# RWKV layer of a hybrid encoder trunk: the two second low-rank rate products as float16 halves instead of float32

## The chip, the cores and the metric

The kernel runs on one core of one Trainium2 chip. The metric is the time of one execution in device microseconds (us); lower is better. Engines: PE (TensorE, matrix products), DVE (VectorE), ACT (ScalarE), POOL (GpSimd) and SP (SyncE, which here issues the DMAs). They run side by side, each its own instructions in order, and wait for one another at semaphores.

## The reference, cut to what matters

A sequence of 528 positions (16 learned ones and 512 given), 1024 wide, passes two layers in float32. Each layer is a half-step feed-forward, a token mixer and a second half-step feed-forward. The mixer of the first layer is RWKV-7, and the change is inside it:

```python
xx = jnp.pad(h, ((0, 0), (1, 0), (0, 0)))[:, :-1] - h
xm = h[:, :, None, :] + xx[:, :, None, :] * mix            # six mixtures: r k v w a g
r, k, v = (three products of 1024 x 1024)
w_log = -jax.nn.softplus(-(w0 + jnp.tanh(xw @ w1) @ w2)) - 0.5   # w1 1024 x 64, w2 64 x 1024
decay = jnp.exp(-jnp.exp(w_log))
a = jax.nn.sigmoid(a0 + (xa @ a1) @ a2)                          # a1 1024 x 64, a2 64 x 1024
g = jax.nn.sigmoid(xg @ g1) @ g2                                 # g1 1024 x 160, g2 160 x 1024
...                                                              # the recurrence over the positions, by head
```

The products with `w2` and `a2`, each of a 64-wide input with 1024 outputs for 528 positions, are the "second low-rank products" or rate products.

## The kernel before

Features lie on the partitions, positions along the free dimension; the 1024 features are eight tiles k = 0..7 of 128. Large products are made of float16 halves: a weight is scaled by 64 and split on ACT into its high half (`split_hi`, L258) and on DVE into the rest (`split_lo`, L264); inputs are split likewise, and a product is the sum of three matmuls: high by high, high by rest, rest by high (`products`, L289). The rate products are the exception here: float32 weights and float32 inputs go into the matmul directly (`rate_product`, L1287), for tile k two matmuls, one for each half of 264 positions (`ALL`), each of 64 rows by 128 columns.

The RWKV part is written out by hand as one list per engine, in the order k, v, "lora", r, chunks. What matters here:

- The v stage (`v_pe`, `v_act`, `v_dve`). ACT ends it with the square root of the key norms (`root`, L1257), DVE with `evict` (L1130) of the last v tile and `split_lo` of the first r weights.
- The lora stage (`lora_pe`, `lora_act`, `lora_dve`). PE makes the first low-rank products of w and a (64 columns each) into banks 6 and 7, then four tiles of the first gate product; behind each of these four it makes two rate products of w (k = 0 and 1, then 2 and 3, and so on). Meanwhile ACT and DVE prepare the inputs of the gate product: `g_prev` (ACT, L999), `g_sum` (DVE, L1003), `g_high` (ACT, L1008), `g_rest` (DVE, L1012), eight of each. Then ACT makes `t_w` = tanh (L1338), DVE `t_a` (L1364), and both go through a loop of four rounds, two k in each, for the r inputs: two `r_prev` (ACT), two `r_sum` and two `r_rest` (DVE), two `r_high` (ACT) and, at the end of each round, two `rate` (ACT, L1294: sigmoid of the rate product plus its bias). Two pairs of banks take turns, so product k waits until `rate` k - 2 has read.
- The r stage (`r_pe`, `r_act`, `r_dve`). PE waits for `rate` w6, then makes sixteen tiles of 24 matmuls. Inside the first, ahead of its step 4, stands rate product a0, and behind each of the first seven tiles one of a1..a7, which waits for `rate` a of the tile before; behind the later ones stand the eight `spread_heads` products (L313). DVE works at the decays' running sums (L1447), the evictions, the weight splits and, once `spread_heads` starts, `rates` (L1436 to L1442).
- Then comes the chunk recurrence, whose first operands wait for `rates` 7.

`t_w`, `t_a`, `w2_sb` and `a2_sb` lie in the storage of `h`, which is spilled to memory meanwhile; w uses partitions 0 to 63, a partitions 64 to 127. The weight buffers `stage` and `split` are 2816 columns wide, of which the RWKV weights use 2048.

The waits ahead of the first w rate product:

```python
if k == 0:
    e.wait_ge(s_w2, 32)
    e.wait_ge(lo_act.sem, lo_act.count("tanh"))
    e.wait_ge(freed, l_at + 1)        # set by DVE's t_a, L1364
if k >= 2:
    e.wait_ge(lo_act.sem, lo_act.count(f"w{k - 2}"))
rate_product(e, "w", k, rate_bank[k % 2])
```

Of the kernel before, what the change touches and what calls it, by code (L numbers as in the profile page):

```python
# [21 lines left out]
F16 = mybir.dt.float16  # L22
ALU = mybir.AluOpType
# [3 lines left out]
P = 128  # L27
# [4 lines left out]
L = META + SEQ  # L32
# [65 lines left out]
def build(nc, xT, vecs, consts, w_gu, w_down, w_rkv, w_l1, w_g1, w_w2, w_a2, w_g2, w_out, w_q, w_k, w_v, b_v,  # L98
          w_o, rel_table, rel_hot, flip_rows, out):
    with ExitStack() as ctx:  # L100
# [195 lines left out]
        def halves(ap2, n):  # L296

            return ap2.rearrange("p (s t) -> p s t", s=2)
# [603 lines left out]
        a2_sb = hflat[HD:P, 1056:2080]  # L902
        t_w = hflat[0:HD, 2080:2608]
        t_a = hflat[HD:P, 2080:2608]
        g2_sb = hflat[:, 1056:3104].rearrange("p (m t) -> p m t", m=2)
        GLO = 160 - P

# [4 lines left out]
        def rwkv(T, T_out, ffn_before):  # L912
# [323 lines left out]
            def v_act(e):  # L1236
                e.wait_ge(km_lo[1], KT)
                e.wait_ge(done, k_end + 1)
                for j in pairs:
                    for z in range(2):  # L1240
                        wa_prev(e, 2 * j, z)
                    for z in range(2):
                        wa_prev(e, 2 * j + 1, z)
                        wa_high(e, 2 * j, z)
                    for z in range(2):
                        wa_high(e, 2 * j + 1, z)
                    split_hi(e, v_after[j])
                    if j == 0:
                        e.wait_ge(s_spill, 16)
                    for k in range(4 * j, 4 * j + 4):  # L1250
                        if k < KT:
                            if k >= 2:
                                e.wait_ge(d_pe.sem, d_pe.count(f"sum{k - 2}"))
                            e.activation(dq[:, k % 2], k_all[:, k, PAD:LP], ACT.Square, scale=v("k_k", k)).then_inc(
                                d_act.sem, d_act.step(f"sq{k}"))
                e.wait_ge(d_pe.sem, d_pe.count(f"sum{KT - 1}"))
                e.activation(halves(norms, n), psum[0:HEADS, 6:8, 0:n], ACT.Sqrt).then_inc(  # L1257
                    d_act.sem, d_act.step("root"))

            def v_dve(e):  # L1260
                e.wait_ge(v_lo, KT)
                e.memset(v_all[:, :, 0:PAD], 0.0).then_inc(padded.sem, padded.step("v"))
                for j in pairs:
                    for z in range(2):
                        wa_sum(e, 2 * j, z)
                    evict(e, v_at[j, 0], j, 0, v_all)
                    for z in range(2):
                        wa_sum(e, 2 * j + 1, z)
                    evict(e, v_at[j, 1], j, 1, v_all)
                    split_lo(e, v_after[j])  # L1270

            def v_pool(e):
                for k in each:
# [7 lines left out]

            rate_bank = [2 * ((g_at + 1) % 3), 6]

            def rate_product(e, q, k, b0):

                for b, (a, m) in enumerate(ALL):
                    last = e.matmul(psum[:, b0 + b, 0:m], (w2_sb if q == "w" else a2_sb)[:, k * P:(k + 1) * P],  # L1287
                                    (t_w if q == "w" else t_a)[:, a:a + m], start=True, stop=True)
                last.then_inc(lo_pe.sem, lo_pe.step(f"{q}{k}"))

            def rate(e, q, k, b0):
                e.wait_ge(lo_pe.sem, lo_pe.count(f"{q}{k}"))
                dst = (c_all if q == "w" else a_all)[:, k, PAD:LP]
                e.activation(halves(dst, n), psum[:, b0:b0 + 2, 0:n], ACT.Sigmoid,  # L1294
                             bias=v("w0" if q == "w" else "a0", k)).then_inc(lo_act.sem, lo_act.step(f"{q}{k}"))

            def lora_pe(e):
                e.wait_ge(w_lo, l_job.n + 1)
                e.wait_ge(wa_lo, 2 * KT)
                e.wait_ge(d_act.sem, d_act.count("root"))  # L1300
                for s, q in enumerate("wa"):
                    for b, (a, m) in enumerate(ALL):
                        last = products(e, psum[s * HD:(s + 1) * HD, 6 + b, 0:m],
                                        lambda wp, k: l_job.split[:, wp, k * P + s * HD:k * P + (s + 1) * HD],
                                        lambda xp, k: x_at[q][:, xp, k, a:a + m], KT)
                last.then_inc(done, 1)
                open_step(e, g_at, g_job)
                k = 0
                for s, (c0, c1) in enumerate([(0, P), (P, 160)]):
                    for b, (a, m) in enumerate(ALL):  # L1310
                        last = products(e, bank((g_at, l_at)[s], b)[0:c1 - c0, 0:m],
                                        lambda wp, k: g_job.split[:, wp, k * 160 + c0:k * 160 + c1],
                                        lambda xp, k: xa0[:, xp, k, a:a + m], KT,
                                        (lambda k: e.wait_ge(g_lo, k + 1)) if s == b == 0 else None)
                        if s == b == 1:
                            last.then_inc(done, 1)
                        for u in range(2):
                            if k == 0:
                                e.wait_ge(s_w2, 32)
                                e.wait_ge(lo_act.sem, lo_act.count("tanh"))  # L1320
                                e.wait_ge(freed, l_at + 1)
                            if k >= 2:
                                e.wait_ge(lo_act.sem, lo_act.count(f"w{k - 2}"))
                            rate_product(e, "w", k, rate_bank[k % 2])
                            k += 1

            def lora_act(e):
                e.wait_ge(wa_lo, 2 * KT)
                for k in range(4):
                    g_prev(e, k)  # L1330
                e.wait_ge(done, v_end + 1)
                for k in each:
                    g_high(e, k)
                    if 0 < k < 5:
                        g_prev(e, k + 3)
                e.wait_ge(done, l_at + 1)
                e.wait_ge(s_spill, 16)
                e.activation(t_w.rearrange("p (s t) -> p s t", s=2), psum[0:HD, 6:8, 0:n],  # L1338
                             ACT.Tanh, scale=1.0 / W_SCALE).then_inc(lo_act.sem, lo_act.step("tanh"))
                e.wait_ge(padded.sem, padded.count("c"))  # L1340
                for k in range(0, KT, 2):
                    for u in range(2):
                        r_prev(e, k + u)
                    for u in range(2):
                        r_high(e, k + u)
                    for u in range(2):
                        rate(e, "w", k + u, rate_bank[u])
                e.wait_ge(done, g_at + 1)
                e.activation(halves(sgate[:, 0], n), psum[:, 2 * (g_at % 3):2 * (g_at % 3) + 2, 0:n], ACT.Sigmoid,
                             scale=1.0 / W_SCALE).then_inc(lo_act.sem, lo_act.step("sg"))  # L1350
                e.wait_ge(s_clear, 1)
                e.activation(halves(sgate[0:GLO, 1], n), psum[0:GLO, 2 * (l_at % 3):2 * (l_at % 3) + 2, 0:n], ACT.Sigmoid,
                             scale=1.0 / W_SCALE).then_inc(lo_act.sem, lo_act.step("sg2"))

            def lora_dve(e):
                for k in range(4):
                    g_sum(e, k)
                for k in each:
                    g_rest(e, k)
                    if 0 < k < 5:  # L1360
                        g_sum(e, k + 3)
                e.wait_ge(done, l_at + 1)
                e.wait_ge(s_spill, 16)
                e.tensor_scalar(t_a.rearrange("p (s t) -> p s t", s=2), psum[HD:P, 6:8, 0:n],  # L1364
                                1.0 / W_SCALE, None, ALU.mult).then_inc(freed, 1)
                e.wait_ge(g_lo, KT)
                e.memset(c_all[:, :, 0:PAD], 0.0).then_inc(padded.sem, padded.step("c"))
                e.memset(a_all[:, :, 0:PAD], 0.0).then_inc(padded.sem, padded.step("a"))
                for k in range(0, KT, 2):
                    for u in range(2):  # L1370
                        r_sum(e, k + u)
                    for u in range(2):
                        r_rest(e, k + u)
                e.wait_ge(lo_act.sem, lo_act.count("sg2"))

                e.memset(eps[:, 2:3], 0.0).then_inc(freed, 1)
# [1544 lines left out]
```

## Time and profile before

| | |
|---|---|
| median of 3 runs | 2217.56 us (2212.68 to 2218.47) |
| profiled execution, its own time | 2215.72 us |
| its span (first to last instruction) | 2213.9 us |
| PE busy | 2128.2 us, 96% of the span |
| DVE busy | 1082.0 us, 49% |
| ACT busy | 810.4 us, 37% |
| POOL busy | 475.1 us, 21% |
| mean granted TensorE clock | 0.99 of full speed |

How to read it: an engine that is busy for nearly the whole span is not by that the bound of each stage; the chain of waits tells which engine the end of a stage hangs on. Matmuls are pipelined, so the duration shown for one (about 280 ns) is longer than its distance to the next (about 117 ns), and a row of n matmuls is best read by its total. The granted clock says at which of its two levels, 2.4 or 1.2 GHz, PE ran: 1.00 or 0.50.

### The profile page before, as it was taken

Reading aid. Unit: us, or ns where it says so; the run is one execution under the profiler, and the core shown is the slowest. Engines: PE = TensorE matmul, PEld = TensorE weight load, DVE = VectorE, ACT = ScalarE, POOL = GpSimd, SP = SyncE. Lnnn points to the kernel's source line nnn. Section 1 sums busy time; section 2 is a strip of 40 time slices with the busy share of each in tenths; the row PEclk is TensorE's granted clock in tenths of the full one; section 3 lists DMA queues with packets and bytes.
Section 4 is the critical chain, followed back from the end, with each engine's and each line's share of the span. In section 5 each row is a group of like instructions: output and inputs, shape, how many; then the busy total and the mean of one; then the engine's idle time right before and its main releaser. Section 6 shows DMA issues by size and latency. Waiting matters only on the chain.

```text
span 2213.9 us, 50941 instructions
## 1 busy us (share of the span) xinstructions
PE 2128.2 (96%) x22780; PEld 1837.6 (83%) x22780; DVE 1082.0 (49%) x1532; ACT 810.4 (37%) x1389; POOL 475.1 (21%) x597
## 2 busy tenths in 40 slices
PE   7999999999899998999999999999999889999997
PEld 6888888777799976788888888888888677888886
DVE  5433324857766656843342373333255648433323
ACT  4333322566233352543332253333232545333310
POOL 2111111440142224511110131111033415111112
PEclk9999999999999999999999999999999999999999
DMA  4322321321000012232232123233213112322311
GB/s 165 132 98 103 132 84 46 109 77 39 13 4 4 4 62 94 82 115 96 96 132 98 39 94 118 96 110 120 78 56 97 48 39 77 134 96 103 131 53 39
DMA packets 29098, 183.43 MB, mean 83 GB/s; under 512 B 3232, under 2 KB 8160, under 8 KB 9936
## 3 DMA queue, kind: packets, MB, share of 16 engines
q1 hardware_dynamic: 28032, 178.79, 23.0%
q8 instruction: 180, 2.95, 0.5%
q0 software_dynamic: 848, 1.37, 0.3%
q14 instruction: 38, 0.31, 0.0%
HBM read 174.31 MB, written 4.30 MB: 81 GB/s over the span
## 4 chain that ended last, share of the span: by engine, by line
PE 82%; DVE 12%; ACT 4%; issue 1%; POOL 1%; DMA 0%; SPq 0%; POOLq 0%; ACTq 0%; DVEq 0%
PE psum L289 69%; PE psum L1660 6%; DVE arena L357 2%; PE psum L1651 1%; DVE arena L405 1%; PE psum L383 1%; ACT arena L2598 1%; PE psum L1684 1%; DVE arena L395 1%; POOL arena L480 1%; PE psum L2389 1%; DVE split L264 1%; DVE arena L2669 1%; DVE arena L331 0%; DVE h L362 0%
## 5 line engine op out<-in xcount | busy, mean ns | idle before, releaser
L289 PE MATMUL psum<-x,split 128*128 128x256 f16 (+1 forms) x5568 | 637.4, 276 | 8.6 <-POOL x L424 7.1
L289 PEld LDWEIGHTS psum<-x,split 128*128 128x128 f16 x5568 | 542.9, 98 | 99.0 <-issue 14.3
L289 PE MATMUL psum<-x,split_more 128*128 128x256 f16 (+1 forms) x2496 | 286.4, 276 | 3.7 <-POOL x L424 2.2
L739 POOL TENSOR_TENSOR arena<-arena 128x256 f16<-128x256 f32 (+1 forms) x176 | 120.5, 685 | 787.3 <-ACT arena L576 787.3
L289 PE MATMUL psum<-x,arena 128*128 128x256 f16 (+2 forms) x2448 | 281.9, 276 | 5.0 <-POOL x L991 3.5
L289 PEld LDWEIGHTS psum<-x,split_more 128*128 128x128 f16 x2496 | 244.0, 98 | 40.7 <-issue 3.6
L289 PEld LDWEIGHTS psum<-x,arena 128*128 128x128 f16 (+1 forms) x2448 | 240.0, 98 | 41.6 <-POOL x L991 5.6
L264 DVE SCALAR_TENSOR_TENSOR split<-stage,split 128x2048 f16<-128x2048 f32 (+1 forms) x77 | 189.9, 2466 | 157.5 <-ACT split L258 157.5
L289 PE MATMUL psum<-arena,split 128*128 128x256 f16 (+1 forms) x2304 | 260.9, 275 | 0.0
L289 PEld LDWEIGHTS psum<-arena,split 128*128 128x128 f16 x2304 | 225.1, 98 | 34.5 <-issue 2.2
L659 DVE SCALAR_TENSOR_TENSOR arena<-psum,arena 128x256 f32<-128x256 f32 (+1 forms) x176 | 75.5, 429 | 312.0 <-ACT arena L570 307.4
L570 ACT ACTIVATE arena<-psum 128x256 f32<-128x256 f32 (+1 forms) x176 | 68.3, 388 | 373.5 <-PE psum L289 373.4
L469 ACT ACTIVATE arena<-arena 128x272 f32<-128x272 f32 (+1 forms) x96 | 38.8, 419 | 359.5 <-DVE arena L456 339.6
L258 ACT ACTIVATE split<-stage 128x2048 f16<-128x2048 f32 (+1 forms) x77 | 156.2, 2028 | 27.1 <-PE psum L289 25.4
L456 DVE TENSOR_SCALAR arena<-psum 128x272 f32<-128x272 f32 (+1 forms) x80 | 33.3, 428 | 249.6 <-PE psum L289 249.6
L576 ACT ACTIVATE arena<-arena 128x256 f16<-128x256 f32 (+1 forms) x176 | 74.1, 421 | 194.2 <-DVE arena L664 194.2
L289 PE MATMUL psum<-arena,split_more 128*128 128x256 f16 (+3 forms) x1248 | 143.5, 275 | 0.3
L480 POOL TENSOR_TENSOR arena<-arena 128x272 f32<-128x272 f32 (+1 forms) x84 | 65.9, 784 | 348.5 <-ACT arena L469 345.4
L289 PEld LDWEIGHTS psum<-arena,split_more 128*128 128x128 f16 (+1 forms) x1248 | 121.2, 98 | 21.1 <-issue 2.6
L289 PE MATMUL psum<-arena 128*128 128x256 f16 (+2 forms) x1200 | 136.7, 275 | 0.0
L289 PEld LDWEIGHTS psum<-arena 128*128 128x128 f16 (+1 forms) x1200 | 117.8, 98 | 16.9 <-POOL arena L1012 0.3
L264 DVE SCALAR_TENSOR_TENSOR split_more<-stage,split_more 128x2048 f16<-128x2048 f32 (+2 forms) x36 | 88.8, 2467 | 80.7 <-ACT split_more L258 80.7
(221 smaller groups left out, 2506.8 us busy)
## 6 DMA issues: line engine op xcount, KB each, us to landing
stage<-in_w_gu SPq DMA_DIRECT2D x88, 1024.0 KB, 4.9
stage<-in_w_down SPq DMA_DIRECT2D x32, 1408.0 KB, 6.1
stage<-in_w_rkv SPq DMA_DIRECT2D x12, 1024.0 KB, 4.9
stage<-in_w_out SPq DMA_DIRECT2D x4, 1024.0 KB, 5.1
stage<-in_w_q SPq DMA_DIRECT2D x4, 1024.0 KB, 4.8
stage<-in_w_o SPq DMA_DIRECT2D x4, 1024.0 KB, 5.9
h_spill<-h SPq DMA_DIRECT2D x1, 2112.0 KB, 12.0
out<-h SPq DMA_DIRECT2D x8, 256.0 KB, 2.1
```

Source lines behind the costliest of these rows:

```text
L258: act.activation(job.split[:, 0, 0:job.cols], stage[:, job.u, 0:job.cols], ACT.Copy, scale=W_SCALE).then_inc(w_hi, 1)
L264: dve.scalar_tensor_tensor(out=job.split[:, 1, 0:job.cols], in0=stage[:, job.u, 0:job.cols], scalar=W_SCALE, in1=job.split[:, 0, 0:job.col ...
L289: last = pe.matmul(o, wt(wp, k), xs(xp, k), start=(k == 0 and wp == 0 and xp == 0), stop=(k == tiles - 1 and wp == 1))
L357: dve.scalar_tensor_tensor(out=tmp[:, k % 4, 0:n], in0=mix_out[:, k, a:a + n], scalar=v("gain", T.post_gain + k), in1=rinv[:, a:a + n], op ...
L456: ins = dve.tensor_scalar(mix_out[:, m, a:a + n], bank(i, z)[:, 0:n], 1.0 / W_SCALE, None, ALU.mult)
L469: act.activation(osq[:, q % 2, 0:n], mix_out[:, m, a:a + n], ACT.Square).then_inc(out_sq, 1)
L480: pool.tensor_tensor(ssum[:, a:a + n], ssum[:, a:a + n], osq[:, q % 2, 0:n], ALU.add).then_inc(out_add, 1)
L570: e.activation(gate_s[:, no % 2, 0:n], bank(i)[:, 0:n], ACT.Sigmoid, scale=1.0 / W_SCALE).then_inc(gate_act, 1)
L576: e.activation(hid[s][:, 0, m, 0:n], hid32[:, no % 2, 0:n], ACT.Copy).then_inc(hid_hi, 1)
L659: e.scalar_tensor_tensor(out=gate_x[:, no % 2, 0:n], in0=bank(i)[:, 0:n], scalar=1.0 / W_SCALE ** 2, in1=gate_s[:, no % 2, 0:n], op0=ALU.m ...
L739: e.tensor_tensor(hid[s][:, 1, m, 0:n], hid32[:, no % 2, 0:n], hid[s][:, 0, m, 0:n], ALU.subtract).then_inc(hid_lo, 1)
L1660: last = e.matmul(o[p0:p0 + HD, q], a[p0:p0 + HD, 4 * f + q, 0:CH], b[p0:p0 + HD, 4 * f + q, 0:CH], start=(z == 0), stop=(z == len(terms) ...
```

## The change

The rate products of w and a are made from float16 halves. Their weights, scaled by 64, are split: the high half is written twice, on both sets of 64 partitions (`high2`), and the rest once (`low2`). The inputs are split too: for w the high half lies on partitions 0 to 63 and the rest on 64 to 127, for a the other way round (`t16`). One matmul of 128 rows then makes high weight by (high + rest) input, a second of 64 rows rest weight by high input. The sigmoid takes the scale 1/64. New semaphores order this, and `freed`, which `t_a` used to raise, is raised by a small memset behind the splits of the inputs.

```diff
+        high2 = {q: split[:, u, :, 2048:2560] for u, q in enumerate("wa")}
+        low2 = stage[:, 0, 2048:2560].bitcast(F16)
+        t16 = {q: stage[:, 1, a0:a0 + L // 2].bitcast(F16) for q, a0 in (("w", 2048), ("a", 2048 + L // 2))}
+        own = {"w": slice(0, HD), "a": slice(HD, P)}
+        other = {"w": slice(HD, P), "a": slice(0, HD)}
@@ v_act, its end
                 e.activation(halves(norms, n), psum[0:HEADS, 6:8, 0:n], ACT.Sqrt).then_inc(
                     d_act.sem, d_act.step("root"))
+                high_rates(e)
@@ v_dve, its end
                     split_lo(e, v_after[j])
+                rest_rates(e)
@@ new
+            def high_rates(e):
+                e.wait_ge(s_w2, 32)
+                for q, src in (("w", w2_sb), ("a", a2_sb)):
+                    for rows in (own[q], other[q]):
+                        ins = e.activation(high2[q][rows], src.rearrange("p (u n) -> p u n", u=2), ACT.Copy, scale=W_SCALE)
+                ins.then_inc(r2_act.sem, r2_act.step("hi"))
+
+            def rest_rates(e):
+                e.wait_ge(r2_act.sem, r2_act.count("hi"))
+                for q, src in (("w", w2_sb), ("a", a2_sb)):
+                    ins = e.scalar_tensor_tensor(out=low2[own[q]].rearrange("p (u n) -> p u n", u=2),
+                                                 in0=src.rearrange("p (u n) -> p u n", u=2), scalar=W_SCALE,
+                                                 in1=high2[q][own[q]], op0=ALU.mult, op1=ALU.subtract)
+                ins.then_inc(r2_dve.sem, r2_dve.step("lo"))
@@ rate_product
-                    last = e.matmul(psum[:, b0 + b, 0:m], (w2_sb if q == "w" else a2_sb)[:, k * P:(k + 1) * P],
-                                    (t_w if q == "w" else t_a)[:, a:a + m], start=True, stop=True)
+                    e.matmul(psum[:, b0 + b, 0:m], high2[q][:, k // 4, n0:n0 + P], t16[q][:, a:a + m], start=True, stop=False)
+                    last = e.matmul(psum[:, b0 + b, 0:m], low2[own[q], k * P:(k + 1) * P], t16[q][own[q], a:a + m],
+                                    start=False, stop=True)
@@ rate
-                e.activation(halves(dst, n), psum[:, b0:b0 + 2, 0:n], ACT.Sigmoid,
+                e.activation(halves(dst, n), psum[:, b0:b0 + 2, 0:n], ACT.Sigmoid, scale=1.0 / W_SCALE,
@@ lora_pe, ahead of the first w rate product
-                                e.wait_ge(s_w2, 32)
-                                e.wait_ge(lo_act.sem, lo_act.count("tanh"))
-                                e.wait_ge(freed, l_at + 1)
+                                e.wait_ge(r2_dve.sem, r2_dve.count("lo"))
+                                e.wait_ge(t_act.sem, t_act.count("w"))
+                                e.wait_ge(t_dve.sem, t_dve.count("w_lo"))
@@ lora_act, behind the tanh
+                e.wait_ge(lo_act.sem, lo_act.count("tanh"))
+                e.activation(t16["w"][own["w"]], t_w, ACT.Copy).then_inc(t_act.sem, t_act.step("w"))
@@ lora_dve, at t_a
-                                1.0 / W_SCALE, None, ALU.mult).then_inc(freed, 1)
+                                1.0 / W_SCALE, None, ALU.mult).then_inc(t_dve.sem, t_dve.step("a"))
+                e.wait_ge(t_dve.sem, t_dve.count("a"))
+                e.tensor_copy(t16["a"][own["a"]], t_a).then_inc(t_dve.sem, t_dve.step("a_hi"))
+                e.wait_ge(t_dve.sem, t_dve.count("a_hi"))
+                e.tensor_tensor(t16["a"][other["a"]], t_a, t16["a"][own["a"]], ALU.subtract).then_inc(
+                    t_dve.sem, t_dve.step("a_lo"))
+                e.wait_ge(t_act.sem, t_act.count("w"))
+                e.tensor_tensor(t16["w"][other["w"]], t_w, t16["w"][own["w"]], ALU.subtract).then_inc(
+                    t_dve.sem, t_dve.step("w_lo"))
+                e.wait_ge(t_dve.sem, t_dve.count("w_lo"))
+                e.memset(eps[:, 3:4], 0.0).then_inc(freed, 1)
```

## Rows read from the trace of the kernel before

**Rows 1.** The page, busy time of each engine.

```profile
PE 2128.2 (96%) x22780; PEld 1837.6 (83%) x22780; DVE 1082.0 (49%) x1532; ACT 810.4 (37%) x1389; POOL 475.1 (21%) x597
```

**Rows 2.** Chain that ended last, 495 to 586 us: start us, us, what.

```profile
495.41 2.20 DVE split L264
497.61 2.72 DVE arena L1003 x4
...
508.30 0.71 DVE h L1364
...
509.93 1.25 DVE h L1003 x2
...
525.16 0.60 ACT arena L1294
...
525.80 1.56 PE psum L289 x12
527.36 1.08 PE psum L1287 x4
...
585.52 0.77 DVE arena L1436
```

**Rows 3.** ACT in order of time, lora stage.

```profile
494.43 2.60 ACT L999 ACTIVATE arena<-arena,vec 128x528 f32<-128x528 f32 x4
...
507.11 1.28 ACT L1338 ACT_TABLE_LOAD   x1
508.40 0.60 ACT L1338 ACTIVATE h<-psum 64x528 f32<-64x528 f32 x1
...
517.14 1.27 ACT L1294 ACTIVATE arena<-psum,vec 128x528 f32<-128x528 f32 x2
```

**Rows 4.** Groups by line and form: count, busy us, mean ns, idle before.

```profile
L1008 ACT ACTIVATE x<-h 128x528 f16<-128x528 f32 x8 | 5.1, 643 | 1.1 <-DVE h L1003 0.9
L258 ACT ACTIVATE arena<-stage 128x1024 f16<-128x1024 f32 x1 | 1.0, 1041 | 0.0
L264 DVE SCALAR_TENSOR_TENSOR split<-stage,split 128x2048 f16<-128x2048 f32 x2 | 4.6, 2287 | 3.5 <-ACT split L258 3.5
L264 DVE SCALAR_TENSOR_TENSOR arena<-stage,arena 128x1024 f16<-128x1024 f32 x1 | 1.6, 1622 | 1.1 <-ACT arena L258 1.1
L1012 DVE TENSOR_TENSOR x<-h,x 128x528 f16<-128x528 f32 x8 | 5.5, 708 | 0.1
L1453 DVE TENSOR_SCALAR h<-h 16x528 f32<-16x528 f32 x1 | 0.4, 415 | 0.0
```

**Rows 5.** POOL in order of time, 494 to 600 us: start us, us, what, idle before.

```profile
585.60 0.95 POOL L1540 MEMSET h<- 128x1024 f32 x1 [90.47 <-PE psum L313]
```

**Rows 6.** PE in order of time, lora stage, and the first spread product.

```profile
505.14 3.69 PE L289 MATMUL psum<-arena,split_more 128*128 128x264 f16 x24
509.15 2.02 PE L1287 MATMUL psum<-h 64*128 64x264 f32 x8 [0.32 <-DVE h L1364]
511.10 2.87 PE L289 MATMUL psum<-arena,split_more 128*128 128x264 f16 x24
513.91 2.04 PE L1287 MATMUL psum<-h 64*128 64x264 f32 x8
...
557.02 1.15 PE L313 MATMUL psum<-h 16*128 16x264 f32 x4
```

**Rows 7.** Busy us of PE, PEld, DVE, ACT, POOL in the r stage; PEclk; DMA share, GB/s.

```profile
527.00:557.50 30.50, 30.50 (x218) 22.80 (x216) 21.94 (x19) 11.13 (x14) 0.00 (x0) 1.00 0.11 36
```

**Rows 8.** The page, costliest groups: count, busy us, mean ns, idle before.

```profile
L289 PEld LDWEIGHTS psum<-arena,split_more 128*128 128x128 f16 (+1 forms) x1248 | 121.2, 98 | 21.1 <-issue 2.6
```

**Rows 9.** The same columns, where the clock was lower and just before.

```profile
392.00:398.00 6.00, 3.68 (x14) 2.17 (x15) 3.72 (x5) 4.55 (x6) 2.82 (x4) 0.50 0.01 3
588.00:592.00 4.00, 0.60 (x10) 0.42 (x10) 3.58 (x7) 1.42 (x3) 0.00 (x0) 1.00 0.15 54
593.00:596.00 3.00, 3.00 (x32) 3.00 (x31) 2.06 (x4) 0.00 (x0) 0.86 (x1) 0.50 0.00 0
```

More of the change, by code:

```diff
@@ L1282, in rwkv @@
             rate_bank = [2 * ((g_at + 1) % 3), 6]
+            r2_act = Steps(sem("rate_weights_high"), ["hi"])
+            r2_dve = Steps(sem("rate_weights_rest"), ["lo"])
+            t_act = Steps(sem("rate_inputs_high"), ["w"])
+            t_dve = Steps(sem("rate_inputs_rest"), ["a", "a_hi", "a_lo", "w_lo"])
+            def high_rates(e):
[11 more added lines that the diff above has]
+                ins.then_inc(r2_dve.sem, r2_dve.step("lo"))
             def rate_product(e, q, k, b0):
+                n0 = (k % 4) * P
                 for b, (a, m) in enumerate(ALL):
-                    last = e.matmul(psum[:, b0 + b, 0:m], (w2_sb if q == "w" else a2_sb)[:, k * P:(k + 1) * P],
-                                    (t_w if q == "w" else t_a)[:, a:a + m], start=True, stop=True)
+                    e.matmul(psum[:, b0 + b, 0:m], high2[q][:, k // 4, n0:n0 + P], t16[q][:, a:a + m], start=True, stop=False)
+                    last = e.matmul(psum[:, b0 + b, 0:m], low2[own[q], k * P:(k + 1) * P], t16[q][own[q], a:a + m],
+                                    start=False, stop=True)
                 last.then_inc(lo_pe.sem, lo_pe.step(f"{q}{k}"))
```

## The prediction

> **What bounds the kernel now.** I read the page first, then the chain of waits over the RWKV part, then each engine in order of time in that stretch, then the granted clock. The page has PE busy for 96% of the span [rows 1], and the first thought is that every matmul made cheaper is time won. The change cheapens 64 matmul records that all lie between 509 and 554 us, so the question is what the ends hang on there. The chain [rows 2] shows two different regimes. From 495.41 to 525.80 it never passes through PE: it goes through DVE and ACT, which split weights, mix the gate inputs, make `t_a` and `t_w` and run the four rounds of the r inputs, and it comes back to PE only when `rate` w6 (ACT, L1294) releases the first r tile at 525.80. I call that moment T. From T to 585.52, where DVE takes up the last `rates`, it runs through PE alone, tile and rate product or spread product in turn. So a product made cheaper ahead of T is won only if ACT and DVE come sooner, one behind T is won whole, and work put on ACT or DVE ahead of T is paid whole.
>
> **The change part by part.**
>
> *Splitting the weights on ACT.* `high_rates` is four ACTIVATEs of 64 x 1024 at 494.43, where ACT now begins its `g_prev` [rows 3]. The same form on 128 partitions takes 1.04 us [rows 4]; I count no discount for half the partitions, since the tanh on 64 partitions takes 0.60 [rows 3] and the ACTIVATE of 528 elements on 128 takes 0.64 [rows 4]. Back to back each start comes 0.09 us sooner than the last end (four L999 in 2.60 us [rows 3]). Sum 4 x 1.04 - 3 x 0.09 = 3.9: ACT ends at 498.3. By itself that would delay the first `g_sum` to about 499.1 (one `g_prev` more), against 497.61 now.
>
> *Splitting the rest on DVE.* `rest_rates` waits for all four and stands ahead of `g_sum` on DVE, so the wait blocks the mixing. DVE is free at 497.6 [rows 2], waits to 498.35, and makes two SCALAR_TENSOR_TENSORs of 64 x 1024. Nearest rows: 1.62 us for 1024 elements, 2.29 for 2048 [rows 4]. Half of 2.29 is 1.15; the two of 2048 ran with POOL idle or nearly so, and POOL has nothing to do from 495 to 585 [rows 5]. I take 1.2 each, 2.4 in all, bounds 2.2 and 3.3. The first `g_sum` then starts at 500.8 instead of 497.61: +3.2 (3.0 to 4.0). The `g_prev` it reads are there by then. The gate chain of 10.7 us (497.61 to 508.30, all DVE and its partner ACT) keeps its length: the delay is handed on whole.
>
> *Splitting the inputs.* Now `t_a` ends at 509.0 and, two memsets on, `r_sum` 0 starts at 509.93 [rows 2]. After the change four instructions stand between: the high copy of a (one source, in SBUF; nearest the TENSOR_SCALAR of 528 elements at 0.415 [rows 4], other bound 0.71 like `t_a`), the rest of a and the rest of w (0.71 each [rows 4]), and a memset of 0.06. Each waits for the one before, some 0.03. Sum 0.44 + 0.74 + 0.74 + 0.1 = 2.0. The rest of w also needs ACT's copy of `t_w`: with the shift of 3.2, table load 510.3, tanh to 512.2, copy (0.64) to 512.9; DVE gets there at 513.4, so that wait costs nothing. I take +1.9 (1.8 to 2.3). On ACT the copy delays `r_prev` by 0.6, covered by the same wait for `r_sum`. What queues behind is the whole loop of rounds.
>
> Together `r_sum` 0 and everything after it on ACT moves by 3.2 + 1.9 = +5.1 (4.8 to 6.3).
>
> *The w products.* Two k's take 2.04 us [rows 6], 8 records of float32. A float16 matmul of 264 columns comes every 0.117 us (24 in 2.81, from 511.10 to 513.91 [rows 6]), whatever its rows by my assumption; 8 of them make 0.94. Four pairs save 4 x 1.04 = 4.2 us of PE, and I book nothing: ACT starts a round's `rate`s every 4.0 us (w2 at 517.14, w6 two rounds on at 525.16 [rows 2, 3]), and between them stand ACT's own work and DVE's `r_sum`. Now PE's round is 4.76 us (509.15 to 513.91 [rows 6]), and it just meets ACT at w6; after it is 3.8 and PE waits for ACT. What the saving buys is idle PE: its last w product ends near 528 and T moves to 530.9.
>
> *The a products.* All behind T: a pair of halves costs 1.08 us on the chain [rows 2]; four float16 matmuls 0.47. Eight save 8 x 0.61 = -4.9. What is late next? From 527 to 557.5, just past the start of the first spread product at 557.02 [rows 6], DVE is busy 21.9 of 30.5 us and ACT 11.1 [rows 7]. DVE has 8.6 us of slack there and loses 4.9 of it, so it comes to its first `rates` just about when PE has the spread product ready, near T + 27; PE wants the result a tile (2.9 us) later. So PE stays the bound and the 4.9 arrives at 585. Bounds: -5.1, and 0 if the pair were no cheaper than float32.
>
> A rule of the Trainium skill speaks against this term: TensorE: Matmul & The Clock Gate, section The mechanism and what overlaps under it, says that a weight load overlaps a running matmul only when it goes to another group of rows. The new pair loads rows that the matmul before uses. By the rule each matmul would pay its load: 98 ns [rows 8] on top of 117. The trace disagrees for the stream of 128-row tiles, whose 24 loads of 98 ns lie inside 2.81 us [rows 6]; the change from 128 rows to 64 it does not show. The sum itself goes by the rows; the other way is rival 2.
>
> *The clock.* Now PE is at 2.4 GHz throughout this stretch. It stood at 0.50 from 392 to 398, where PE was busy for 3.68 of 6 us, and from 593 to 596, behind 4 us with 0.60 us of work [rows 9]. After the change PE is thin twice: from 505.14, where the first gate tile waits for one `g_rest` at a time up to 511.5, to 514.2, where `w_lo` comes; and from about 528 to T = 530.9. I expect the lower level both times. The first costs nothing or little: even at half speed for a whole round (1.9 for the pair, 5.6 for the tile) w2 is ready at 522.6, where ACT wants it at 522.3. The second falls on the r tiles, which are the bound: 3 us at half speed cost 1.5 (0 to 3). The same page of the skill, section What's actually happening, has the throttled clock as the default that activity releases; the trace agrees, as the rows show.
>
> *The rest.* The sigmoid gets a constant scale: nothing. The buffers are columns that the RWKV weights do not use, so no DMA waits. No queue of SP or POOL is moved past.
>
> Sum: 5.1 - 4.9 + 1.5 = +1.7 us on the profiled execution's own 2215.72, so 2217.4. The median of the runs shown is 2217.56, 1.8 above; I add the 1.7 to that: 2219.3. With the bounds: from 4.8 - 5.1 + 0 = -0.3 to 6.3 - 4.9 + 3 = +4.4, and +/-2 for the drift that the three times show: 2215 to 2224 for this case.
>
> **The rivals.**
>
> *1. Hidden, and the w saving counts.* If ACT or DVE had slack ahead of T, T would not move late, and if the rounds hung on PE it would come 4.2 sooner: -4.2 - 4.9 = -9.1, 2208.5. For it: PE's 4.78 us per round is longer than ACT's 3.97, and PE idles 0.32 us [rows 6]. Against it: `rate` w2 starts at 517.14, over a microsecond after its product ended, and the chain leaves out PE.
>
> *2. Loads do not overlap.* By the rows, 117 ns [rows 6] and a load of 98 ns [rows 8] one after the other. Then a product costs 4 x 0.215 = 0.86, the a term is 8 x 0.22 = -1.8, and the sum 5.1 - 1.8 + 1.5 = +4.8: 2222.4. Still inside what I call no change.
>
> *3. Slower: PE stays at 1.2 GHz through the rounds.* Place: the four rounds from 514.2 on. At half speed a round is 2 x (2.81 + 0.94) = 7.5 us against ACT's 4.0; PE has w6 at 514.2 + 3 x 7.5 + 1.0 = 537.7 and T is 538.4, 7.5 later than my 530.9. Sum +1.7 + 7.5 = +9.2: 2226.8. It decides once the lower level lasts over some 7 us beyond 514. For it: the level held for 6 us at 392 to 398 [rows 9]. Against it: PE was busy for just 3.68 of those 6 us, with 14 matmuls, and the rounds keep it over nine tenths busy.
>
> *4.* That the products are not replaced cannot be: the matmuls stand in the diff in the old ones' place.
>
> **How the numbers follow.** Forecast 0.68; rival 1 0.07; rival 2 0.12; rival 3 0.08; something that none covers 0.05. A measurement of this kernel tells about 0.3%, 6.7 us, from no change. Forecast and rival 2 lie within it nearly whole, rival 1 below, rival 3 above, and drift puts a few hundredths of the others out. So faster 0.08, same 0.79, slower 0.13. The range leaves out most of rival 1 and the end of rival 3: 2212 to 2226.
>
> **What would show it.** In the changed profile: four new ACT records ending near 498.3 and two of about 1.2 us on DVE behind them; the first `g_sum` near 500.8; `t_a` at 511.5; `r_sum` 0 near 515.0; the first r tile at 530.9, released by ACT L1294, behind some 3 us of idle PE; 4 matmuls of a rate product in 0.47 us on the chain; the last `rates` at 585.5 + 0.2 + what the clock costs. I am wrong if the first r tile starts before 529, if an a product takes over 0.7 us, or if the granted clock is 0.50 for more than 4 us behind T.

## The result

The changed kernel takes 2220.35 us (median of 13, 2218.81 to 2223.43) against 2216.83 us (median of 13, 2212.42 to 2218.49) of the kernel before. The ratio is 1.0022, 95% interval 1.0015 to 1.0029: slower by 3.3 to 6.4 us (the medians lie 3.5 us apart). Forecast were 2219.3, 2212 to 2226, and no change that can be told with 0.79. The time and the range hold, and the difference is below the 6.7 us that the forecast took as its mark; thirteen runs of each kernel show all the same that it is a loss. Of the mechanism, three terms do not hold.

The profiled execution has a span of 2221.4 us, and at 2223.43 us it is the slowest of the thirteen. Its mean granted clock is 0.986 against 0.990: executions also differ in stretches that the change does not touch. So I measure the change by one stretch, the same in every run: from the start of the root of the key norms on ACT to the first matmul of the chunk recurrence (`MATMUL`, 64x128, x64, on PE). Inside it lies everything that the diff touches. Each stretch below is read from one profiled execution of its kernel. How well it repeats can be seen where kernels have a part in common: the first `r_sum` comes 21.52 or 21.53 us after the root in each of the four whose splits stand as in the changed kernel. In the kernel before, the stretch runs from 493.94 to 591.61, 97.67 us. Line numbers after are higher: L999, L1003, L1012, L1294 are now L1005, L1009, L1018, L1323; `high_rates` is L1301, `rest_rates` L1307, the splits of the inputs on DVE L1398 to L1403, the two matmuls of a rate product L1315 (128 rows) and L1316 (64 rows), and the last `rates` L1477.

The page after, against [rows 1]: PE's busy time has not fallen at all.

```profile
PE 2129.8 (96%) x22780; PEld 1834.9 (83%) x22780; DVE 1085.6 (49%) x1538; ACT 815.8 (37%) x1394; POOL 474.9 (21%) x597
```

The root and the splits of the weights on ACT, against the first of [rows 3]:

```profile
494.40 0.58 ACT L1263 ACTIVATE h<-psum 16x528 f32<-16x528 f32 x1
494.89 4.24 ACT L1301 ACTIVATE split<-h 64x1024 f16<-64x1024 f32 x4
```

The chain that ended last after (start us, us, what), against [rows 2]:

```profile
494.98 0.95 ACT split L1301
...
498.07 1.06 ACT split L1301
...
499.16 1.22 DVE stage L1307
...
501.64 2.80 DVE arena L1009 x4
...
513.16 0.44 DVE stage L1398
...
513.63 0.70 DVE stage L1400
...
514.36 0.71 DVE stage L1403
...
515.21 0.38 PE psum L1315
...
517.92 4.66 PE psum L289 x24
...
524.21 2.80 PE psum L289 x24
527.01 0.22 PE psum L1315
527.23 0.21 PE psum L1316
...
533.29 1.50 PE psum L289 x12
534.79 0.11 PE psum L1315
534.90 0.22 PE psum L1316
535.12 0.22 PE psum L1315
535.34 0.21 PE psum L1316
...
590.37 0.76 DVE arena L1477
```

What to see: the chain now holds the new splits, each behind the other, and then, from 515.21 on, it runs through PE. Before, it ran through ACT and DVE up to the first r tile. All but the first matmul of a rate product take 0.21 or 0.22 us on it where 0.117 was forecast, and the gate tile at 517.92 takes 4.66 us where the next takes 2.80. The columns of the granted clock say why, against [rows 9] (busy us and count of PE, PEld, DVE, ACT, POOL; PEclk; DMA share, GB/s):

```profile
504.00:508.00 4.00, 2.96 (x24) 2.07 (x22) 3.82 (x7) 2.90 (x5) 0.00 (x0) 1.00 0.00 0
508.00:512.00 4.00, 1.82 (x10) 0.77 (x11) 4.00 (x7) 3.81 (x7) 0.00 (x0) 0.93 0.02 4
512.00:516.00 4.00, 2.12 (x9) 0.79 (x7) 3.74 (x9) 3.01 (x5) 0.00 (x0) 0.50 0.00 0
516.00:520.00 4.00, 4.00 (x16) 2.02 (x16) 2.62 (x5) 3.34 (x5) 0.00 (x0) 0.50 0.01 2
520.00:524.00 4.00, 4.00 (x24) 2.44 (x21) 2.79 (x4) 3.67 (x6) 0.00 (x0) 0.79 0.00 0
524.00:528.00 4.00, 4.00 (x30) 2.73 (x30) 2.40 (x5) 3.40 (x7) 0.00 (x0) 1.00 0.00 0
```

PE had ten matmuls between 508 and 512; its clock fell to the lower level at 511.4 and stood there until 521.6.

From here on times are counted from the root's start. Three marks: the first `r_sum`, the first r tile (T), the end of the stretch.

| | first r_sum | first r tile | r tile to end | stretch |
|---|---|---|---|---|
| before | 15.91 | 31.86 | 65.81 | 97.67 |
| after | 21.52 | 38.83 | 63.23 | 102.06 |
| difference | +5.61 | +6.97 | -2.58 | +4.39 |

The distance from the first `r_sum` to T is 15.95 us before and 17.31 after: 1.36 of the delay of T arises between the two.

### The profile page after: what moved, and what is told of

It reads as the page before. It is cut to its first block, busy times and chain, and to the rows that moved or that the text cites. A ratio compares the mean times of both kernels' runs of the same rounds, so it can differ in the third digit from the quotient of the medians.

```text
span 2221.4 us, 50952 instructions
## 1 busy us (share of the span) xinstructions
PE 2129.8 (96%) x22780; PEld 1834.9 (83%) x22780; DVE 1085.6 (49%) x1538; ACT 815.8 (37%) x1394; POOL 474.9 (21%) x597
## 4 chain that ended last, share of the span: by engine, by line
PE 82%; DVE 11%; ACT 3%; issue 1%; POOL 1%; DMA 0%; SPq 0%; POOLq 0%; ACTq 0%; DVEq 0%
PE psum L289 69%; PE psum L1701 6%; DVE arena L357 2%; PE psum L1692 1%; ACT arena L2639 1%; DVE arena L405 1%; PE psum L1725 1%; PE psum L383 1%; DVE arena L395 1%; POOL arena L480 1%; DVE split L264 1%; PE psum L2430 1%; DVE arena L2710 1%; DVE arena L331 0%; DVE h L362 0%
```

## The experiments

Each starts from the changed kernel. Ratios are to the kernel before, measured beside each. The whole kernel is a coarse measure here: the intervals are some 4 us wide, so the readings rest on the stretch.

**The price of a float16 pair.** `x1_rows128`:

```diff
-                    last = e.matmul(psum[:, b0 + b, 0:m], low2[own[q], k * P:(k + 1) * P], t16[q][own[q], a:a + m],
+                    last = e.matmul(psum[:, b0 + b, 0:m], low2[:, k * P:(k + 1) * P], t16[q][:, a:a + m],
```

> The second matmul of a rate product takes all 128 rows of the rest weights and of the inputs instead of the 64 it should; so it adds wrong terms, and only the time is read. The stretch from the root of the key norms (ACT) to the first chunk product (PE) is 97.7 us in the kernel before and 102.1 in the changed one. Theory A: a float16 matmul that takes other rows than the one before pays its weight load, 0.216 us instead of 0.117. Then all matmuls of a rate product fall to 0.117, an a product to 0.47 us from 0.76, PE's round in the w stage to 3.8 us, below ACT's 4.0, and the stretch to about 98.4 (w stage -1.4, a products -2.3), or up to 99.9 if the clock then falls ahead of the r tiles. Theory B: 0.216 is the price of a pair with weights from these buffers, rows or not: then nothing moves, 102.1. Whole kernel: by A about 2217, by B 2220.

PE in order of time, the second w round and the first r tile:

```profile
520.69 0.28 PE L1315 MATMUL psum<-stage,split 128*128 128x264 f16 x1
520.80 0.28 PE L1316 MATMUL psum<-stage 128*128 128x264 f16 x1
520.91 0.28 PE L1315 MATMUL psum<-stage,split 128*128 128x264 f16 x1
521.03 0.28 PE L1316 MATMUL psum<-stage 128*128 128x264 f16 x1
...
532.20 2.07 PE L289 MATMUL psum<-x,split 128*128 128x272 f16 x9 [2.75 <-ACT arena L1323]
```

The distance from one to the next is 0.11 us: theory A. The weight loads (PEld) show where the rest of it was. In the changed kernel the load for a 64-row matmul begins 0.21 us after the start of the 128-row matmul ahead of it, together with its own matmul:

```profile
534.62 0.28 PE L1315 MATMUL psum<-stage,split 128*128 128x264 f16 x1
534.83 0.09 PEld L1316 LDWEIGHTS psum<-stage 64*128 64x128 f16 x1 [0.22 <-issue]
534.83 0.28 PE L1316 MATMUL psum<-stage 64*128 64x264 f16 x1
```

In x1_rows128 it begins with the matmul ahead:

```profile
520.69 0.10 PEld L1316 LDWEIGHTS psum<-stage 128*128 128x128 f16 x1
```

T falls to 37.47, 1.36 less, although the clock was at 0.50 from 512 to 516 here too, and PE now waits 2.75 us for ACT there. The stretch is 99.03 (forecast 98.4 to 99.9). Whole kernel 2216.15 us, ratio 1.0005 (0.9995 to 1.0014).

**Order inside a product.** `x2_grouped` puts the two 128-row matmuls first and the two 64-row ones behind them:

```diff
                 for b, (a, m) in enumerate(ALL):
                     e.matmul(psum[:, b0 + b, 0:m], high2[q][:, k // 4, n0:n0 + P], t16[q][:, a:a + m], start=True, stop=False)
+                for b, (a, m) in enumerate(ALL):
                     last = e.matmul(psum[:, b0 + b, 0:m], low2[own[q], k * P:(k + 1) * P], t16[q][own[q], a:a + m],
```

> Only the order inside a rate product changes: both 128-row matmuls first, then both 64-row ones. Theory A (the price lies on each change of rows): the second of each kind comes 0.117 us after the first, the first of each kind 0.216 after its forerunner; two changes less in a product: a w pair 1.33 us instead of 1.73, an a product 0.56 to 0.66 instead of 0.76, the stretch about 100.1. Theory B (a 64-row matmul costs 0.216 by itself): both 64-row ones cost 0.216 and both 128-row ones 0.117; the totals are the same or near, but the second 64-row one shows 0.216. Theory C (neither; all four stay at 0.216): stretch 102.1.

PE in order of time, the third w round (the second matmuls are L1317 here):

```profile
525.43 0.40 PE L1315 MATMUL psum<-stage,split 128*128 128x264 f16 x2
525.76 0.40 PE L1317 MATMUL psum<-stage 64*128 64x264 f16 x2
526.09 0.40 PE L1315 MATMUL psum<-stage,split 128*128 128x264 f16 x2
526.42 0.40 PE L1317 MATMUL psum<-stage 64*128 64x264 f16 x2
```

Every group of two takes 0.33 us, of whichever kind: one at 0.11 and one at 0.22, as theory A has it. By B the 64-row groups would take 0.43 and the others 0.23. Stretch 99.03; I had expected 100.1 and had not seen that a w round of 4.1 us would leave ACT as the bound (PE waits 1.20 us at T). From T to the end it is 61.56 us against 63.23: 1.67 less for two changes of rows fewer in each of eight products, 0.10 us per change. Ratio 1.0008 (0.9998 to 1.0017).

**The splits of the weights, moved.** `x3_early`:

```diff
@@ v_act, behind each square
+                            if k in (2, 6):
+                                high_rates(e, "w" if k == 2 else "a")
@@ v_act, its end
-                high_rates(e)
@@ v_dve, behind split_lo of job j
+                    if j < 2:
+                        rest_rates(e, "wa"[j])
@@ v_dve, its end
-                rest_rates(e)
```

PE's wait for the rest of the weights becomes one for that of a.

> The weight splits move to where ACT and DVE wait for PE in the v stage: ACT's two w copies behind the square of k = 2, the a copies behind that of k = 6; DVE's rest of w behind its split of the first job, the rest of a behind the second. My theory: the whole 3.6 us that the splits take on the chain (root to the first gate mixture) are paid because nothing hides them; there they fit in idle gaps of 3 us (ACT) and over 5 us (DVE), so the first r_sum comes 3.6 us sooner relative to the root and the stretch is 98.5 us with the clock low as in the changed kernel, 97.1 with it high; whole kernel about 2216. Rival: the delay was PE's (dear products and low clock); then T moves by less than 1.5 and the stretch stays above 100.5.

DVE and ACT in the v stage; the idle time before is in brackets:

```profile
460.50 1.22 DVE L1309 SCALAR_TENSOR_TENSOR stage<-h,split 64x1024 f16<-64x1024 f32 x1 [2.91 <-ACT split L1303]
458.36 2.11 ACT L1303 ACTIVATE split<-h 64x1024 f16<-64x1024 f32 x2
461.60 0.74 ACT L1260 ACTIVATE h<-arena,vec 128x528 f32<-128x528 f32 x1 [1.13 <-PE psum L305]
```

ACT still waits for PE behind the new copies, and the root starts 37.75 us after the first product of the norms (PE L305), as before: so they cost nothing there either. T is 33.87, 2.0 behind that of before, and the stretch 97.11: 5.0 less than after and 0.6 less than before, as forecast for a high clock. (The low level lasted only 3.4 us here.) PE does not wait at T, which is 0.06 us later than the first `r_sum` plus 15.95. Whole kernel 2216.26 us, ratio 1.0005 (0.9995 to 1.0014). The stretch's gain over before is too small for the whole to show.

**The w part undone.** `x4_a_only` keeps w in float32: `w2_sb` by `t_w`, no split of either, the waits for `tanh` and `freed` as before.

```diff
+                    if q == "w":
+                        last = e.matmul(psum[:, b0 + b, 0:m], w2_sb[:, k * P:(k + 1) * P], t_w[:, a:a + m], start=True, stop=True)
+                        continue
@@ high_rates, rest_rates
-                for q, src in (("w", w2_sb), ("a", a2_sb)):
+                for q, src in (("a", a2_sb),):
@@ lora_act, lora_dve
-                (the copy of t_w, the rest of w, the memset)
```

> The w part undone: w weights and inputs stay float32, only a is made of halves (one pair of ACT copies, one DVE rest of weights, two DVE splits of inputs). My theory: the w products' saving is worth nothing since the stretch ahead of the r tiles hangs on ACT and DVE; undoing it takes 2.3 us of splits off the chain: first r_sum +2.4 us against the kernel before (changed kernel +5.6), the a products keep their -2.6, and the stretch is 97.5 (up to 99 with a low clock). Rival: the w products' saving counts; then the stretch is as long as the changed kernel's, 102.1, or longer by up to 1.2 (four pairs at 0.3).

T is 36.17 and the stretch 99.40. That is 2.7 less than after, so the w part of the change, its splits and its saving taken together, is a loss by itself; but 0.4 more than I allowed. The clock stood at 0.50 here too:

```profile
511.17 3.22 PE L1316 MATMUL psum<-h 64*128 64x264 f32 x8 [0.32 <-DVE h L1396]
514.32 4.98 PE L289 MATMUL psum<-arena,split_more 128*128 128x264 f16 x24
519.22 2.04 PE L1316 MATMUL psum<-h 64*128 64x264 f32 x8
```

This round of PE lasts 8.05 us and the one behind it 4.78. PE does not catch up: it does not wait at T, which comes 17.69 us after the first `r_sum` (18.48) and not 15.95. Ratio 1.0006 (0.9996 to 1.0015).

**The clock in the w stage.** `x6_fill` adds matmuls that nobody reads:

```diff
+                def gate_ready(k):
+                    if k >= 2:
+                        fill(e, 7)                 # 240 columns each, into the free bank pair
+                    e.wait_ge(g_lo, k + 1)
@@ ahead of the first w product
+                                fill(e, 16)
```

> The changed kernel with matmuls that nobody reads added on PE where it waits: seven of 240 columns ahead of each of the last six steps of the first gate tile and sixteen ahead of the first w product. They take no time that PE had use for. Theory A: the granted clock fell in the w stage because PE was thin there, and the low clock cost 1.4 us at the first r tile (PE's rounds at 0.216 us a matmul would else be just behind ACT's). Then the clock stays at 1.00 through the stage and the stretch is 100.6 instead of 102.1. Theory B: the stage hangs on ACT and DVE and the low clock costs nothing: 102.1 within 0.3.

Busy and clock, the windows of above:

```profile
508.00:512.00 4.00, 3.79 (x34) 2.79 (x32) 4.00 (x7) 3.81 (x6) 0.00 (x0) 1.00 0.00 0
512.00:516.00 4.00, 4.00 (x37) 3.23 (x34) 3.74 (x9) 2.81 (x5) 0.00 (x0) 1.00 0.00 0
516.00:520.00 4.00, 3.91 (x30) 2.70 (x29) 2.43 (x4) 3.53 (x5) 0.00 (x0) 1.00 0.00 2
```

The clock stays up, T is 37.47 and the stretch 100.71: theory A. T is the same as in x1_rows128 to the hundredth: that is where ACT and DVE allow it, and either cure of PE gets there. The whole kernel does not show the 1.4 us: 2220.24 us, ratio 1.0026 (1.0017 to 1.0036), no better than the change. The nine runs spread over 7.6 us and the profiled one, 2216.31, is the fastest of them. The four slowest, 2221.14 to 2223.88, have a mean clock of 0.988 or 0.989; but two at 0.992 took 2220.2 as well, so the clock alone does not account for it, and where the gain goes stays open.

**The splits of the inputs on POOL.** `x5_early_pool` is x3_early and

```diff
@@ POOL, behind its first memset of the stage
+                for q, t, sm, at in (("w", t_w, t_act, "w"), ("a", t_a, t_dve, "a_hi")):
+                    e.wait_ge(sm.sem, sm.count(at))
+                    e.tensor_tensor(t16[q][other[q]], t, t16[q][own[q]], ALU.subtract).then_inc(t_pool.sem, t_pool.step(q))
@@ lora_dve
-                (the rest of a, the rest of w, the memset)
```

The first w product and a0 wait for POOL's results, and `t_a` raises `freed` again.

> The early weight splits of x3_early, and the two rests of the inputs on POOL, which is idle there, instead of DVE; DVE keeps the high copy of a, ACT that of w, and DVE's r_sum no longer queues behind three splits. My theory (every us put on ACT and DVE ahead of the first r tile is paid): the delay of that tile against the kernel before falls from 2.0 (x3_early) to about 0.7 us, set by ACT's one copy and by PE, whose w stage now takes 4.5 us a round from about 511; the stretch from the root of the key norms to the first chunk product is 95.8 us (before 97.7, x3_early 97.1), or up to 1.5 more with the clock low in the w stage. Rival: POOL's subtraction (1.2 us for 528 elements against DVE's 0.7) delays the first w product so much that nothing is won: 97.1 or more.

DVE and POOL in order of time:

```profile
511.16 2.73 DVE L1009 SCALAR_TENSOR_TENSOR h<-arena,omm,h 128x528 f32<-128x528 f32 x2
```

```profile
510.54 2.79 POOL L1579 TENSOR_TENSOR stage<-h,stage 64x528 f16<-64x528 f32 x2 [14.70 <-ACT stage L1374]
```

Missed: T is 33.96 and the stretch 97.20, as x3_early. The instruction pair that took 1.32 us on DVE after the change takes 2.73 beside POOL, which also needs 2.79 for two subtractions. What DVE no longer did, it paid in slower work. Of this the Trainium skill (GPSIMD Engine Reference, section Specifications) says that POOL shares its SBUF interfaces with DVE and contends with DVE instructions that have two SBUF inputs; the trace agrees. Ratio 1.0002 (0.9993 to 1.0012).

**All together.** `x7_all` is x5_early_pool with the 128-row second matmul. `x8_all_fill` adds `fill` in PE's waits, the last 24 right ahead of the first r tile:

```diff
+                fill(e, 24, True)
                 e.wait_ge(lo_act.sem, lo_act.count("w6"))
                 for q, (j, s) in enumerate(in_order):
```

> x5_early_pool with the 128-row second matmul of x1_rows128, which adds the product of the other quantity's rest weights by the inputs' rest (both rests, so a term some 2 to the minus 22 of the product). Each part of the loss taken away: first r tile +0.5 us against before, an a product at 0.44 instead of 1.08. The stretch is 93.1 us with the clock high, 94.6 if it falls in the 2.5 us in which PE then waits ahead of the r tiles; against 97.7 before. Whole kernel 3.0 to 4.5 us faster than before, some 2212 (ratio 0.998). The rival, that the saving is always given back later, would leave the stretch at 96.5 or more, or the stretch short and the whole unchanged.

> x7_all with matmuls that nobody reads in PE's waits: three ahead of each of the last six steps of the first gate tile, twelve ahead of the first w product, 24 of 64 columns of weights ahead of the first r tile. If the clock falls in x7_all ahead of the r tiles, this keeps it at 1.00 and is 1.5 us shorter in the stretch: 93.1. If it does not fall there, no difference; if the added matmuls stand in the way, longer by up to 1 us.

The windows ahead of and behind the first r tile, x7_all:

```profile
525.00:529.00 4.00, 1.43 (x12) 0.78 (x10) 2.87 (x5) 3.75 (x8) 0.00 (x0) 1.00 0.00 0
529.00:535.00 6.00, 5.86 (x37) 4.32 (x38) 1.39 (x4) 4.44 (x7) 0.00 (x0) 0.72 0.01 3
```

and x8_all_fill:

```profile
525.00:529.00 4.00, 4.00 (x35) 3.02 (x33) 2.88 (x5) 3.75 (x7) 0.00 (x0) 1.00 0.00 0
529.00:535.00 6.00, 5.83 (x52) 4.92 (x52) 1.89 (x4) 5.39 (x8) 0.00 (x0) 1.00 0.00 0
```

T is 33.86 and 33.87. From T to the end x7_all needs 61.56 us (x1_rows128 the same) and x8_all_fill 59.88: the wait of 2.7 us ahead of the r tiles costs 1.7 us by the clock (1.5 forecast). T itself is missed: +2.0 against before where +0.5 was forecast, since this forecast was written together with that of x5_early_pool and has the same fault. So x7_all's stretch, 95.42, lies above the 94.6 that I gave as its upper end, and x8_all_fill's, 93.75, above 93.1. Whole kernels 2213.85 us, ratio 0.9993 (0.9984 to 1.0001), not clear of no change, and 2210.52 us, ratio 0.9982 (0.9973 to 0.9991): x8_all_fill is faster than the kernel before, and its interval lies wholly below that of the changed one (1.0015 to 1.0029).

**POOL or ACT.** `x9_late_a` takes the rests back to DVE and makes both halves of a later, behind the first two `r_rest`; ahead of the first w product it has six `fill` instead of twelve:

```diff
                     for u in range(2):
                         r_rest(e, k + u)
+                    if k == 0:
+                        (the high half of a, then its rest)
```

> x8_all_fill with the inputs' rests back on DVE, but of a neither half made until DVE has a gap in the first round of the r inputs; only the rest of w (0.7 us) stands ahead of r_sum. Theory: in x5, x7 and x8 the first r tile came 2.0 us late against before because POOL's two subtractions run beside DVE's first two r_sum, which then take 2.7 us instead of 1.4, and ahead of that 0.6 of copies. Without POOL the first r tile is 0.8 us late (34.0 to 32.7 us after the root of the key norms, 31.9 before) and the stretch from that root to the first chunk product is 92.5 us (x8_all_fill 93.75, before 97.7). Rival: the delay is ACT's copy and table load, not POOL; then it stays at 93.5 or more.

```profile
508.46 0.71 DVE L1413 TENSOR_SCALAR h<-psum 64x528 f32<-64x528 f32 x1
...
509.87 0.70 DVE L1416 TENSOR_TENSOR stage<-h,stage 64x528 f16<-64x528 f32 x1 [0.70 <-ACT stage L1388]
...
511.42 1.32 DVE L1009 SCALAR_TENSOR_TENSOR h<-arena,omm,h 128x528 f32<-128x528 f32 x2
```

T is 33.26, the stretch 93.15: between theory and rival. Without POOL the pair takes 1.32 again, but DVE now waits 0.70 us for ACT's copy of `t_w`, which the forecast had left out. Whole kernel 2212.62 us, ratio 0.9986 (0.9977 to 0.9995). Against x8_all_fill it is 0.6 us shorter in the stretch; whether it is as a whole the two overlapping intervals cannot tell.

## Why the prediction was right or wrong

*Right: what the work ahead of T costs.* Forecast +5.1 for everything from the first `r_sum` on, measured +5.61. The weight splits took 3.65 instead of 3.2, since the four ACTIVATEs follow at 1.06 us and do not overlap by the 0.09 of [rows 3]: 4.24 for 3.9. The two DVE instructions took 1.22 each (1.2), the splits of the inputs 1.96 (1.9). x3_early takes the first part away and gets it back whole, as "paid whole" had it.

*Wrong: "four float16 matmuls 0.47".* An a product takes 0.76 on the chain, over the 0.7 that the prediction named as a sign of being wrong, and the a term is -2.6 for -4.9. x1_rows128 and x2_grouped show that the 0.1 us is paid where a matmul takes other rows than the one before, and the load rows show how: with the same rows the load (98 ns [rows 8]) begins with the matmul ahead and lies under it, with other rows it begins 0.21 us later. This is rival 2, for which I had 0.12, and also its price: the chain leaves the change back to 128 rows to the tile behind, and from the start of a0 (534.62) to the start of what follows (535.48) it is 0.86 us, as rival 2 has it. Its term came out as -1.8 and not as -2.6 because a float32 product, too, costs more than its 1.08: its first matmul comes 0.21 us behind the tile's last one, where 0.12 is the distance inside a tile. With 128 rows throughout, the eight products give -5.9 (x8_all_fill: 65.81 to 59.88), more than my -4.9. The sentence of the Trainium skill that I set aside (TensorE: Matmul & The Clock Gate, section The mechanism) does not fit as it is worded: it lets a load overlap only when the group of rows differs, and the trace has loads overlapping at the same rows and standing free where 64 and 128 rows alternate. The section also lets a load for a background weight buffer go ahead, which would fit the stream of equal rows; no row here shows it. The two sets of rows here overlap; sets that share no row were not run.

*Wrong: "PE waits for ACT" ahead of T.* With 0.216 us a matmul a round of PE is 4.54 us, not 3.8, and stays above ACT's 4.0. So PE, late by the splits and slow by the clock, set T at 533.23 instead of 530.9: 1.36 us beyond what ACT and DVE allow. x1_rows128 and x6_fill each take away one of the two causes, and each alone removes all 1.36. It takes both.

*Wrong in the place: the clock.* I expected the low level both times and charged the second. The first cost (its part of the 1.36): "nothing or little" counted on rounds of 3.8 us to catch up. The low level lasted until 521.6, over 7 us beyond 514, which is the mark that rival 3 set; the loss was 1.36 and not its 7.5, since the clock was back before PE's second round began (522.4). The second did not come, since the dear matmuls left no wait there. Where the matmuls are cheap, x1_rows128 and x7_all, the second comes as forecast and costs 1.7 us (1.5 forecast).

*Right in what comes of it: the w saving earns nothing.* x4_a_only, without the saving and without the splits that it needs, is 2.7 us shorter. No run takes the two apart.

The sum: forecast 5.1 - 4.9 + 1.5 = +1.7; measured in the stretch 5.61 + 1.36 - 2.58 = +4.39, and +3.3 to +6.4 for the whole. Three errors add 0.5, 1.36 and 2.3, and one, the 1.5 for the clock, takes away: the change is 2.7 us more than forecast. That 2220.35 still lies near 2219.3 is luck in part, since the median that I started from was 0.7 above that of all thirteen runs; and 2.7 us are little beside a range of 14. The change itself is near that of rival 2 (+4.8, though as 5.1 - 1.8 + 1.5), and the chance of it was set too low: the a term rested on an assumption ("whatever its rows") that no row of before showed. Nor did the upper end of the sum, +4.4, use the bound of 0 that the a term had been given; with it the end is +9.3, and the +4.39 of the stretch lies well within.

## What to carry to other kernels

Work that is taken off PE pays only where PE ends the stage, and what prepares it has to stand where its engines wait: here the same splits cost 3.6 us in one place and nothing in another, two idle gaps earlier. In a stream of short float16 matmuls keep the rows of the weights the same; taking 128 rows for the smaller one too costs nothing and saved 0.1 us per change. (In these runs the added rows held the other quantity's rest, which adds a small wrong term; rows of zeros would be needed, and were not run.) And before you trust a saving on PE, ask what its clock does in the gap that the saving opens.

## What the runs showed of the hardware

- A float16 matmul of 264 columns comes 0.11 us after its forerunner when both take 128 rows and 0.216 when one takes 64 and the other 128 (x1_rows128, the changed kernel). Two of the same kind in a row pay once: 0.33 us (x2_grouped).
- Between 508 and 512 PE ran ten matmuls, busy for 1.82 us, and the clock fell to its lower level, 1.2 GHz; it came back only after 10.2 us, although PE was busy for 8.3 of them (the changed kernel). In x7_all the clock stood at the lower level for 3.4 us behind a plain wait of 2.7 us.
- Matmuls that nobody reads kept the clock up both times, and the stretch became 1.36 us (x6_fill) and 1.7 us (x8_all_fill) shorter.
- Two DVE instructions with two inputs in SBUF took 2.73 us beside POOL at work (x5_early_pool) and 1.32 without (x9_late_a).
- A gain of a microsecond in one stretch need not show in the whole: x6_fill is 1.4 us shorter than the changed kernel in the stretch and not as a whole, with nine runs 7.6 us apart and mean clocks of 0.988 to 0.993.
